# Sums of squares and decay rows as split single-pass products, TensorE without loops, fewer score tiles and a shared last sum

**Profile.** One profiled execution on the slowest core, in us unless ns is written; L12 is line 12 of the kernel. 1 busy time (PEld: TensorE's weight loads), 2 busy tenths in 40 slices (PEclk: granted clock), 3 DMA queues, 4 the chain that ended last, 5 costly groups with the idle time before them and its releaser, 6 DMA issues.

```text
span 2461.2 us, 43726 instructions
## 1 busy us (share of the span) xinstructions
PE 2424.1 (98%) x15970; PEld 2211.0 (90%) x15970; DVE 1608.5 (65%) x2432; ACT 1177.0 (48%) x1658; POOL 91.4 (4%) x117
## 2 busy tenths in 40 slices
PE   9999999999999999999999999999999989999997
PEld 7888999999998888888888888999999979999986
DVE  7777867755666666566656666555565466766755
ACT  6555554534645444334443445554454354545542
POOL 0000000000001000000000001000000100000001
PEclk9999999999999999999999999999999999999998
DMA  6545884466666666666666656655555535645553
GB/s 250 163 159 160 224 234 103 122 170 183 178 191 184 188 187 198 189 179 186 189 196 179 186 166 200 174 140 158 144 153 133 163 107 155 165 129 151 154 154 103
DMA packets 750265, 415.08 MB, mean 169 GB/s; under 512 B 44368, under 2 KB 738640, under 8 KB 750160
## 3 DMA queue, kind: packets, MB, share of 16 engines
q1 hardware_dynamic: 749328, 411.29, 59.1%
q10 hardware_dynamic: 832, 2.36, 0.3%
HBM read 408.35 MB, written 2.10 MB: 167 GB/s over the span
## 4 chain that ended last, share of the span: by engine, by line
PE 90%; DVE 4%; ACT 3%; issue 2%; DMA 1%; ACTq 0%; DVEq 0%; SPq 0%
PE ps_unit L253 31%; PE ps_unit L255 16%; PE ps_unit L258 11%; PE ps_unit L260 11%; PE ps_unit L259 11%; DVE w_lo L238 1%; ACT w_hi L231 1%; PE ps_score L1037 1%; PE ps_norm L882 0%; PE ps_out L882 0%; DMA raw<-in_w_fox 0%; PE ps_score L655 0%; DVE work L370 0%; PE ps_score L600 0%; PE ps_score L656 0%
## 5 line engine op out<-in xcount | busy, mean ns | idle before, releaser
L238 DVE TENSOR_TENSOR w_lo<-raw,w_hi 128x1024 fp32r<-128x1024 f32 (+1 forms) x748 | 876.6, 1213 | 216.9 <-ACT w_hi L231 216.6
L231 ACT ACTIVATE w_hi<-raw 128x1024 fp32r<-128x1024 f32 (+1 forms) x768 | 776.6, 1042 | 425.6 <-PE ps_unit L260 220.4
L253 PE MATMUL ps_unit<-a_hl,w_hi 128*128 128x512 f32 x1840 | 651.7, 396 | 4.7 <-DVE w_lo L238 3.3
L253 PE MATMUL ps_unit<-b_hl,w_hi 128*128 128x512 f32 x1792 | 629.5, 394 | 0.6 <-DVE w_lo L238 0.6
L255 PE MATMUL ps_unit<-a_hl,w_lo 128*128 128x256 f32 x1840 | 516.1, 280 | 0.0
L255 PE MATMUL ps_unit<-b_hl,w_lo 128*128 128x256 f32 x1792 | 502.6, 280 | 0.0
L253 PEld LDWEIGHTS ps_unit<-a_hl,w_hi 128*128 128x128 f32 x1840 | 345.5, 188 | 89.4 <-issue 10.2
L253 PEld LDWEIGHTS ps_unit<-b_hl,w_hi 128*128 128x128 f32 x1792 | 336.5, 188 | 77.1 <-DVE w_lo L238 0.9
L258 PE MATMUL ps_unit<-b_hl,w_hi 128*128 128x272 f32 (+1 forms) x1376 | 401.6, 292 | 1.1 <-DVE w_lo L238 0.7
L260 PE MATMUL ps_unit<-b_hl,w_lo 128*128 128x272 f32 (+1 forms) x1376 | 396.2, 288 | 0.0
L259 PE MATMUL ps_unit<-b_hl,w_hi 128*128 128x272 f32 (+1 forms) x1376 | 394.3, 287 | 0.0
(11 more groups left out here) (392 smaller groups left out, 2106.4 us busy)
## 6 DMA issues: line engine op xcount, KB each, us to landing
raw<-in_attn_w_in SPq DMA_DIRECT2D x96, 512.0 KB, 4.9
raw<-in_gla_w_in SPq DMA_DIRECT2D x96, 512.0 KB, 4.7
raw<-in_w_in SPq DMA_DIRECT2D x88, 512.0 KB, 4.8
raw<-in_w_ffn_gate SPq DMA_DIRECT2D x88, 512.0 KB, 4.5
raw<-in_w_ffn_up SPq DMA_DIRECT2D x88, 512.0 KB, 4.6
raw<-in_w_fox SPq DMA_DIRECT2D x64, 512.0 KB, 4.3
raw<-in_w_ffn_down SPq DMA_DIRECT2D x64, 512.0 KB, 4.7
raw<-in_w_out SPq DMA_DIRECT2D x32, 512.0 KB, 4.4
```

The costliest lines, as they stand in the source:

```text
L231: act.activation(hi[:, b % 4, 0:size], raw[:, b % 8, 0:size], ACT.Copy)\
L238: dve.tensor_tensor(lo[:, b % 4, 0:size], raw[:, b % 8, 0:size], hi[:, b % 4, 0:size], ALU.subtract).then_inc(lo_ready, 1)
L253: pe.matmul(dst.rearrange("p (a n) -> p a n", a=2), wh, x2[:, :, k0 + k, 0:T], start=start and k == 0, stop=False)
```

**Starting point.**

| | before |
|---|---|
| median of three runs | 2463.26 us |
| profiled execution, its own time | 2463.02 us |
| its span | 2461.2 us |
| TensorE busy | 2424.1 us (98%), 15970 products |
| VectorE busy | 1608.5 us (65%) |
| ScalarE busy | 1177.0 us (48%) |
| GpSimd busy | 91.4 us (4%) |
| TensorE share of the chain that ended last | 90% |
| mean granted clock of TensorE | 0.995 |

**Task.**

```python
def _rms(x, gain):
    xf = x.astype(jnp.float32)
    y = xf * lax.rsqrt(jnp.mean(xf * xf, axis=-1, keepdims=True) + RMS_EPS)
    return (y * gain.astype(jnp.float32)).astype(x.dtype)
...
def _fox_attention(q, k, v, log_f):        # q, k through _rms per head
    c = jnp.cumsum(log_f, axis=1).transpose(0, 2, 1)
    ...
        s = jnp.einsum('bhqd,bhkd->bhqk', qi, kh, preferred_element_type=jnp.float32) * scale
        s = s + ci[..., :, None] - c[:, :, None, :]
        p = _masked_softmax(s, kpos[None, :] <= qpos[:, None])
...
def attention_mixer(h, w_in, q_norm, k_norm, w_out, ang_row, ang_col):
    q = apply_axial_rope(rmsnorm(q, q_norm), ang_row, ang_col)
    k = apply_axial_rope(rmsnorm(k, k_norm), ang_row, ang_col)
...
def gla_chunked(q, k, v, g, strict):
    b = jnp.cumsum(gc, axis=3)
    q_dec = qc * jnp.exp(b)
    k_inv = kc * jnp.exp(-b)
    k_end = kc * jnp.exp(b_last - b)
    scores = jnp.einsum('bhncd,bhnsd->bhncs', q_dec, k_inv)
...
def second_block(x, ...):
    for i in range(DEPTH_2):
        y = rmsnorm(h, pre_norm[i])
        y = attention_mixer(...) if i == 0 else gla_mixer(...)
        h = h + rmsnorm(y, post_norm[i])
    return h[:, N_META:]
```

**Change tried.** The squares of fox heads and of the second block's attention are split into a high part (ScalarE) and a low part (VectorE), and the sum is taken by two fp32r products with one broadcast column of 1/128. The decay row of a fox head is split once, and two fp32r products with a broadcast selector column replace one float32 product of ones with a row that VectorE made per head. In a fox head one unit's split is done in halves, one before and one after the exponentials and weights of the softmax. In the linear attention, keys and queries in different halves of the tokens share one product over 128 columns instead of two over 64. TensorE's loops are written out. Of the eight last sums, four are done by TensorE (two identity products) with a copy by ScalarE, four stay on VectorE, and GpSimd has none.

```diff
         con = sb("con", [P, N_K])
+        exact = sb("exact", [P, 1 + FOX_H], F32R)
+        ones_128 = exact[:, 0:1].broadcast_to([P, P])
         VEC = sb("vec", [P, N_VA + N_VB])
...
                 eng.dma_start(dst[:, :, 1], src[:, :, 1]).then_inc(tail_full[b % 8], 16)
-        def split_hi(act, U, n, i, size=HB * P, tails=None):
-
-            for h in range(2):
+        def split_hi(act, U, n, i, size=HB * P, tails=None, halves=(0, 1)):
+
+            for h in halves:
                 b = 2 * U + h
...
                    .then_inc(hi_ready, 1)
-        def split_lo(dve, U, n, i, size=HB * P):
-            for h in range(2):
+        def split_lo(dve, U, n, i, size=HB * P, halves=(0, 1)):
+            for h in halves:
                 b = 2 * U + h
...
         fcm = W[:, 3072:3328]
+        fsq_h, fsq_l = B2[:, 0, 12:14, 0:T], B2[:, 1, 12:14, 0:T]
+        c_hi_r, c_lo_r = B2[0:FOX_H, 0, 14, 0:T], B2[0:FOX_H, 1, 14, 0:T]
         fsm = W[:, 3584:3592]
...
         def fox_scores(pe, h):
             pe.wait_ge(fx_qk, 2 * h + 2)
-            pe.wait_ge(fx_cm, h + 1)
+            pe.wait_ge(fx_cm, 1)
+            one_h = exact[0:FOX_H, 1 + h:2 + h].broadcast_to([FOX_H, P])
             for q0, cols, nk in ((P, slice(0, T), T), (0, slice(T, T + P), P)):
                 dst = psS[0][:, cols]
                 pe.matmul(dst, fq[:, q0:q0 + P], fk[:, 0:nk], start=True, stop=False)
-                mm = pe.matmul(dst, ones[:, 0:P], fcm[:, 0:nk], start=False, stop=True)
+                pe.matmul(dst, one_h, c_hi_r[:, 0:nk], start=False, stop=False)
+                mm = pe.matmul(dst, one_h, c_lo_r[:, 0:nk], start=False, stop=True)
             mm.then_inc(fx_s, 1)
         def fox_turn(pe, h):
...
         def fox_ssq(pe, h, first=False):
-            pe.wait_ge(fx_sq, 2 * h + 2)
+            pe.wait_ge(fx_sq, 4 * h + 4)
             if not first:
                 pe.wait_ge(fx_nrm, 2 * h)
-            pe.matmul(psN[:, :], i128, fsq.rearrange("p a n -> p (a n)"), start=True, stop=True)\
-              .then_inc(fx_ssq, 1)
+            pe.matmul(psN[:, :].rearrange("p (a n) -> p a n", a=2), ones_128, fsq_h, start=True, stop=False)
+            pe.matmul(psN[:, :].rearrange("p (a n) -> p a n", a=2), ones_128, fsq_l, start=False, stop=True).then_inc(fx_ssq, 1)
         def fox_root(act, h):
             act.wait_ge(fx_ssq, h + 1)
...
             dve.tensor_tensor(BL[:, h, 0:T], psO[:, 0:T], BH[:, h, 0:T], ALU.subtract)\
                .then_inc(fx_olo, 1)
-        def fox_decay(dve, h):
-
-            dve.tensor_scalar(fcm[0:FOX_H, :], c_row, con[0:FOX_H, bass.ds(K_ID + h, 1)], None,
-                              ALU.mult).then_inc(fx_cm, 1)
-
+        def fox_square_hi(act, h):
+            act.wait_ge(fx_sq, 4 * h + 2)
+            act.activation(fsq_h, fsq, ACT.Copy).then_inc(fx_sq, 1)
+
+        def fox_square_lo(dve, h):
+            dve.wait_ge(fx_sq, 4 * h + 3)
+            dve.tensor_tensor(fsq_l, fsq, fsq_h, ALU.subtract)\
+               .then_inc(fx_sq, 1)
         def area(lo_c, n, p=P, a=2):
             return W[0:p, lo_c:lo_c + n].rearrange("p (a n) -> p a n", a=a)
...
         y_gain, y_prod = sem("y_times_gain"), sem("y_times_rms")
-        y_sum, y_pool = sem("y_plus_x"), sem("y_plus_x_pool")
-        Y_POOL, Y_DVE, Y_STORE = (0, 3), (1, 2, 4, 5, 6, 7), (1, 0, 2, 4, 3, 5, 6, 7)
+        y_sum, y_pe, y_act = sem("y_plus_x"), sem("y_plus_x_pe"), sem("y_plus_x_copied")
+        y_banks = [b[:, :].rearrange("p (k n) -> p k n", k=2) for b in (psS[0], psS[1], psT[0], psT[1])]
+        Y_PE, Y_DVE, Y_STORE = (0, 1, 2, 4), (3, 5, 6, 7), (0, 1, 3, 2, 4, 5, 6, 7)
         U_AT = U_END1
...
         O_GA, O_GL = 0, 2 * GQ_KV
         s_banks = [psS[0], psS[1], psT[0], psT[1], psN]
+        asq_h, asq_l = A2[:, 0, 13:16, :], A2[:, 1, 13:16, :]
+
         def ga_ssq(pe, j, first=False):
-            pe.wait_ge(aq_sq, j + 1)
+            pe.wait_ge(aq_sq, 3 * j + 3)
             if not first:
                 pe.wait_ge(aq_pa, j)
                 pe.wait_ge(aq_pd, j)
             for n, b in enumerate((psT[0], psS[0], psS[1])):
-                mm = pe.matmul(b[:, 0:TM], i128, asq[:, n], start=True, stop=True)
+                pe.matmul(b[:, 0:TM], ones_128, asq_h[:, n], start=True, stop=False)
+                mm = pe.matmul(b[:, 0:TM], ones_128, asq_l[:, n], start=False, stop=True)
             mm.then_inc(aq_ssq, 1)
         def ga_swap(sp, j):
...
         def ga_square(act, j):
             act.activation(asq, aw, ACT.Square).then_inc(aq_sq, 1)
+            act.wait_ge(aq_sq, 3 * j + 1)
+            act.activation(asq_h, asq, ACT.Copy).then_inc(aq_sq, 1)
+
+        def ga_square_lo(dve, j):
+            dve.wait_ge(aq_sq, 3 * j + 2)
+            dve.tensor_tensor(asq_l, asq, asq_h, ALU.subtract).then_inc(aq_sq, 1)
         def ga_root(act, j):
             act.wait_ge(aq_ssq, j + 1)
...
-        lkr = [[(0, (n + 1) * GLA_C) for n in range(GC)], [(n * GLA_C, T) for n in range(GC)]]
+        lkr = [[(0, GLA_C), (0, P), (0, P + GLA_C), (P, T)], [(0, P), (GLA_C, T), (P, T), (P + GLA_C, T)]]
+        lqf = [lk[:, 0, GC - 1, :, 0:P], lk[:, 1, 0, :, P:T]]
+        lke = [[(0, GLA_C), (0, P), (0, P + GLA_C), (0, T)], [(0, T), (GLA_C, T), (P, T), (P + GLA_C, T)]]
...
                                    lqd[:, s, c, n * GLA_C:(n + 1) * GLA_C], start=c == 0, stop=c == 1)
                 return mm
             for t in range(2):
-                for n in range(GC):
-                    own = n // 2 == t
-                    pair(psS[t][:, n * GLA_C:(n + 1) * GLA_C], 0 if n // 2 >= t else 1, n, t)
-                    if own:
-                        pair(psS[t][:, T + (n % 2) * GLA_C:T + (n % 2 + 1) * GLA_C], 1, n, t)
+                for n in (2 * t, 2 * t + 1):
+                    pair(psS[t][:, n * GLA_C:(n + 1) * GLA_C], 0, n, t)
+                    pair(psS[t][:, T + (n % 2) * GLA_C:T + (n % 2 + 1) * GLA_C], 1, n, t)
+                for c in range(2):
+                    pe.matmul(psS[t][:, (1 - t) * P:(2 - t) * P], lk[:, t, 2 - t, c, t * P:(t + 1) * P],
+                              lqf[t][:, c, :], start=c == 0, stop=c == 1)
             for n in range(GC):
                 for c in range(2):
                     mm = pe.matmul(psT[1][0:META, n * GLA_C:(n + 1) * GLA_C], lkm[:, n, c, :],
...
                 k = lcum[:, s, :, k0 + 1 - s:k1 + 1 - s]
                 dq = lqd[:, s, :, n * GLA_C:(n + 1) * GLA_C]
                 dk = lk[:, s, n, :, k0:k1]
+                if n == (GC - 1, 0)[s]:
+                    far = lcum[:, s, :, P:P + 1].broadcast_to([P, 2, P])
+                    if s == 0:
+                        dve.tensor_tensor(lqf[0], lcum[:, 0, :, P + 1:T + 1], far, ALU.subtract)
+                    else:
+                        dve.tensor_tensor(lqf[1], far, lcum[:, 1, :, 0:P], ALU.subtract)
                 if s == 0:
                     dve.tensor_tensor(dq, q, ref(GLA_C), ALU.subtract)
                     dve.tensor_tensor(dk, ref(k1 - k0), k, ALU.subtract)
...
             for n in range(GC):
-                k0, k1 = lkr[s][n]
+                k0, k1 = lke[s][n]
                 ins = act.activation(lk[:, s, n, :, k0:k1], lk[:, s, n, :, k0:k1], ACT.Exp,
...
                 dve.tensor_tensor(lkm, lkm, lqk[:, 2:4, T:TM].unsqueeze(1)
                                   .broadcast_to([P, GC, 2, META]), ALU.mult)
+            dve.scalar_tensor_tensor(out=lqf[s], in0=lqk[:, 0:2, (1 - s) * P:(2 - s) * P], scalar=1.0 / 16,
+                                     in1=lqf[s], op0=ALU.mult, op1=ALU.mult)
             for n in range(GC):
                 k0, k1 = lkr[s][n]
...
             for s in range(2, 4):
                 mm_unit(pe, U_AO + s, 4, 0, A2, TM)
-            with pe.Fori(1, 4) as i:
+            for i in range(1, 4):
                 for s in range(4):
                     mm_unit(pe, U_AO + s, 4, i, A2, TM)
...
             pe.matmul(psN[:, 0:T], i2048, SQ[:, 1, 0:T], start=False, stop=True).then_inc(s_nrm, 1)
+            for m, b in zip(Y_PE, y_banks):
+                pe.matmul(b, ident, X[:, 2 * m:2 * m + 2, 0:T], start=True, stop=False)
+            for m, b in zip(Y_PE, y_banks):
+                pe.wait_ge(y_prod, m + 1)
+                pe.matmul(b, ident, y[:, 2 * m:2 * m + 2, 0:T], start=False, stop=True).then_inc(y_pe, 1)
         def act_second(act):
...
             act_norm(act, 5, T)
+            for n, (m, b) in enumerate(zip(Y_PE, y_banks)):
+                act.wait_ge(y_pe, n + 1)
+                act.activation(X[:, 2 * m:2 * m + 2, 0:T], b, ACT.Copy).then_inc(y_act, 1)
         def dve_second(dve):
...
                         ga_copy_d(dve, j - 1)
+                    ga_square_lo(dve, j)
                     unit(5, avr)
...
                     pool_square(pool, 67 + 4 * i + s, (s + 1) % 2, T)
-            for m in Y_POOL:
-                pool.wait_ge(y_prod, m + 1)
-                pool.tensor_tensor(X[:, 2 * m:2 * m + 2, 0:T], X[:, 2 * m:2 * m + 2, 0:T],
```

(47 more changed lines are left out.)

**Forecast.** TensorE, busy 98% of the span, was taken to bound the kernel. Gains of 5.0, 3.5, 2.8 and 3.2 us, with 0 for loops, summed to 14.5 us, so 2448.8 us, range 2442 to 2455.

**Outcome.** New time over old: 0.996, so close to no change.

The changed kernel takes 2453.36 us (median of six runs, 2452.74 to 2453.97) beside 2463.20 us for the kernel before, so 9.84 us less; the ratio is 0.996 with an interval of 0.9948 to 0.9971. Forecast were 2448.8 us (2442 to 2455). The time lies inside the range, but the gain is two thirds of the 14.4 us that the forecast and this median of before put apart.

The account below looks back on a forecast made before the run.

Parts of the forecast that it names:

- Sums of squares of the second block's attention: Second block's attention: three float32 sums per head shortened by 0.21 us each as split products, 5.0 us over eight heads.
- Score tiles of the linear attention: Linear attention's scores: 20 products left of 24, 0.22 us each, 3.5 us less over four heads.
- Fox heads: Fox heads: sum of squares 0.87 to 0.46 us, decay products 0.65 to 0.36; half of 5.6 us counted, 2.8.
- Last sums: Kernel's end: twelve VectorE operations at 0.62 us, 7.4 us instead of 10.66 for fourteen, so 3.2 us go.
- Loops: TensorE's loops written out: little gain, since TensorE is hardly idle at loop ends; counted as 0.
- The fear that the written-out program: Instruction fetch stalls at some fifty former loop bodies, 0.4 us each, plus 0.7 per fox head: about 2468 us; slower 0.03.

**Why the time lay in the range though three steps of the prediction missed.**

**Main cause.** The kernel is 9.84 us faster because TensorE, busy 99% of the span, has less to do in two places where nothing else ends last. With only the split sums of squares of the second block's attention and the fewer score tiles of the linear attention, on top of the old kernel, the time was 8.44 us less. With the shared last sums added as well it was 9.19 us less, with TensorE's loops written out too 11.79, and with the fox heads' part too, which is the whole change, 9.84. All four are differences from the kernel before.

**Sums of squares of the second block's attention: right.** The step was that three sums of 0.46 us become 0.25 us each, 5.0 us over eight heads, and that the extra copies hide behind a following unit. The trace shows a new product every 0.12 us, and heads 44.54 us apart instead of 45.13: 0.59 us a head, 4.7 us in all. TensorE never waits for the copies. The Trainium skill (TensorE: Matmul & The Clock Gate, section Step-by-step: what each phase is for) says that the next weights are loaded while the current product runs, and that back-to-back products then follow each other by their columns. The trace agrees: products over 272 columns start 0.12 us apart, with loads of 0.19 us beside them.

**Score tiles of the linear attention: right.** The step was 24 products of 0.22 us less four, 0.88 us a head, 3.5 us in all. The heads are 84.59 us apart instead of 85.44, 0.85 us a head and 3.4 us.

**Fox heads (the heads with a decay row): wrong, in sign.** The step priced the decay product at 0.36 us instead of 0.65 and the sum of squares at 0.46 instead of 0.87, and counted half of that as a gain of 2.8 us. With the fox heads' part alone put back as before, the changed kernel became 1.95 us faster. Two things failed.

The first is the decay products. They were priced like the dense stream of products over 128 rows, but they have operands with 8 rows. In the trace, the load for the first of them starts 0.33 us after the load before it ended, and the load for the next product with 128 rows 0.14 us after. The scores of a head rose from 1.23 to 1.73 us. With the same products taken over 128 rows, 120 of them zero, at most 0.03 us lay between two loads, the scores took 1.06 us and the kernel 2.7 us less than with 8 rows. The same section of the Trainium skill says that the number of rows doesn't matter for the load's time. The trace agrees (a load took 0.18 us at 8 rows and 0.19 at 128); what cost the time here was the later start of the loads.

The second is the sum of squares. It became 0.29 us shorter on TensorE (0.86 to 0.57), but it must wait for a high copy and a low subtraction, which stand behind a unit's split in the programs of ScalarE and VectorE: TensorE waited 3.7 us for them over the fox heads, 1.5 us of it in the first head. With this sum alone put back to float32 the kernel took 1.5 us less. The prediction had named the two added steps and answered them by halving the gain; it didn't follow them through the programs of ScalarE and VectorE. One part did go well: before the change TensorE waited 2.0 us in the fox heads for low parts of weight blocks, and after it these waits are gone. The divided split may be the reason, but no run has it alone, and none joins the decay products over 128 rows with the float32 sum.

**Last sums: right on VectorE, too large in time.** The step was that twelve operations of 0.62 us instead of fourteen, some at 0.99, bring the end 3.2 us forward. VectorE did end 3.3 us sooner after its first operation. But the kernel took only 0.8 to 1.4 us less by this part: 9.19 us less than before the change with it and 8.44 without it in the kernel with loops, 9.84 with it and 8.42 without it in the changed kernel. The step left out what comes after VectorE. Eight stores of 256 KB keep the DMA engines full (share 1.01 to 1.04, 340 to 344 GB/s) until near 2451 us, and the end came 4.93 us after VectorE's last operation instead of 2.95. With half of the stores left out it came 3.65 us after it, and the kernel took 1.1 us less. Leaving stores out also spares SyncE their issues, so how much of this is transfer and how much issue isn't separated. The step's 0.99 us for an operation beside GpSimd was misread, though its total of 10.66 us is right: 0.99 is the mean of three, of which two took 0.61 and the third, which ran beside an operation of GpSimd, 1.67.

**Loops: too small.** The step was that written-out loops bring nothing, since TensorE is hardly idle. Two kernels that differ in loops alone differ by 2.6 us in time (2453.46 and 2450.88). Their traces show 0.37 us over six fox heads and 0.58 us from there to a point in the feed-forward layer, of which 0.25 us is lost again later. About 1 us more lies in a stretch with a wait for a load of gate weights; it isn't settled whether this belongs to the loops. The fear that the written-out program, 2.06 MB of instructions instead of 1.15, would stall TensorE at former loop bodies was not borne out: no such wait shows in the trace. No run shows the 0.4 and 0.7 us at which these stalls were priced, and the time put on them was added up wrongly: fifty stalls of 0.4 us and eight of 0.7 are 25.6 us, so about 2474 us and not 2468.

The errors partly cancelled, and that was luck: the fox step missed by 4.8 us (2.8 forecast, -1.95 measured) and the last sums by about 2, while writing out the loops gave up to 2.6 us that were not counted. Without these 2.6 us the time would by these differences have been about 2456 us, outside the range of 2442 to 2455.

**What to carry to other kernels.**

Where TensorE sets the pace, a float32 product replaced by two split ones, and pairs of short products merged into one, were worth what the trace priced them at where the operands were ready a unit ahead. Price a product by a row with the same number of rows and columns, and follow the new steps that feed it through the programs of their engines before counting half a gain. At the end of a kernel, count what follows the last operation as well: when the sums came sooner and closer together here, the stores became the end.

**What was not expected of the hardware.**

- Where products with operands of 8 rows stand between products over 128 rows, gaps of 0.33 and 0.14 us opened between the weight loads at the first two switches, and the scores of a head took 1.73 us. Over 128 mostly zero rows the gaps were at most 0.03 us and the scores took 1.06 us.
- The fox heads after the change alternate between 25.84 and 26.84 us (scores at 102.20, 128.04, 154.88 and 180.72 us). In the long ones TensorE waits 0.74 us for the low part of the squares; in the short ones it doesn't wait for it. The kernel before had 26.3 us each time.
- GpSimd beside VectorE at the end of the kernel before: GpSimd's operation ran from 2448.37 to 2450.01 us. VectorE's two operations of 128 by 512 that started before it took 0.61 us each; the third, started at 2448.81, took 1.67 us. After the change, without GpSimd, five of them took 3.10 us.
